# Final LayerNorm moved into the output transpose, and the GLA scores issued one step ahead

## The diff under test

In the GLA loop the score matmul and the mask product of step n+1 are issued ahead of the output matmuls of step n. At the group's end `layernorm` is no longer called; the raw R32 is transposed, and each tile of 128 tokens by 1024 features gets its mean and variance on VectorE from PSUM, is scaled and shifted on its way out of PSUM on ScalarE, and is multiplied by the gain and added to the bias on VectorE. Gain and bias are loaded once, at the start, broadcast over the partitions.

```diff
+        S.dma('sp', G2B2[:, 0, :], lno_d[0:1, :].partition_broadcast(P), writes=['g2'], sem='g2')
+        S.dma('sp', G2B2[:, 1, :], lno_d[1:2, :].partition_broadcast(P), writes=['b2'], sem='b2')
...
             for pair in range(2):
-                for tt in range(4):
-                    for hl in range(2):
...
+                steps = [(tt, hl) for tt in range(4) for hl in range(2)]
+
+                def emit_sT(tt, hl, pair=pair):
+                    nonlocal sm_pos
+                    h = pair * 2 + hl
                     tsl = slice(tt * P, (tt + 1) * P)
-                    for hl in range(2):
-                        h = pair * 2 + hl
-                        vslot = 12 + 2 * tt + (h // 2)
-                        vc0 = (h % 2) * 256
-                        qd = sm_pos % 4
-                        bsT = 4 + 2 * (sm_pos % 2)
-                        sm_pos += 1
-                        S.op('pe', lambda e, h=h, tsl=tsl, bsT=bsT: e.matmul(PSB[bsT][:, 0:P], AR[:, 4 + h, tsl], AR[:, h, tsl], start=True, stop=True),
-                             reads=ark(4 + h, h), writes=psk(bsT))
-                        S.op('dve', lambda e, qd=qd, bsT=bsT: e.tensor_tensor(SM[:, qd, :], PSB[bsT][:, 0:P], MU[:, :], ALU.mult),
-                             reads=psk(bsT) + ['mu'], writes=[('sm', qd)])
-                        for dvc in range(2):
-                            b_o = hl * 2 + dvc
-
-                            def fno(e, h=h, tsl=tsl, qd=qd, dvc=dvc, b_o=b_o, vslot=vslot, vc0=vc0, tt=tt):
-                                e.matmul(PSB[b_o][:, tsl], AR[:, vslot, vc0 + dvc * P:vc0 + (dvc + 1) * P], SM[:, qd, :], start=True, stop=False)
-                                return e.matmul(PSB[b_o][:, tsl], Sbf[:, h, dvc * P:(dvc + 1) * P], AR[:, h, tsl], start=False, stop=True)
-                            S.op('pe', fno, reads=ark(vslot, h) + [('sm', qd), ('Sbf', h)], writes=[('ps', b_o, tt)])
-                        bkv = 5 + 2 * (kv_pos % 2)
-                        kv_pos += 1
-                        S.op('pe', lambda e, h=h, tt=tt, bkv=bkv, vslot=vslot, vc0=vc0: e.matmul(
-                            PSB[bkv][:, 0:256], AR[:, 8 + tt, h * P:(h + 1) * P], AR[:, vslot, vc0:vc0 + 256], start=True, stop=True),
-                            reads=ark(8 + tt, vslot), writes=psk(bkv))
-                        S.op('dve', lambda e, h=h, tt=tt, bkv=bkv: e.scalar_tensor_tensor(
-                            Sst[:, h, :], Sst[:, h, :], TMP[:, 4 + h, tt * P + P - 1:tt * P + P], PSB[bkv][:, 0:256], ALU.mult, ALU.add),
-                            reads=[('Sst', h)] + psk(bkv) + tk(4 + h), writes=[('Sst', h)])
-                        S.op('act', lambda e, h=h: e.activation(Sbf[:, h, :], Sst[:, h, :], AF.Copy), reads=[('Sst', h)], writes=[('Sbf', h)])
+                    qd = sm_pos % 4
+                    bsT = 4 + 2 * (sm_pos % 2)
+                    sm_pos += 1
+                    S.op('pe', lambda e: e.matmul(PSB[bsT][:, 0:P], AR[:, 4 + h, tsl], AR[:, h, tsl], start=True, stop=True),
+                         reads=ark(4 + h, h), writes=psk(bsT))
+                    S.op('dve', lambda e: e.tensor_tensor(SM[:, qd, :], PSB[bsT][:, 0:P], MU[:, :], ALU.mult),
+                         reads=psk(bsT) + ['mu'], writes=[('sm', qd)])
+                    return qd
+
+                pend_qd = emit_sT(*steps[0])
+                for si, (tt, hl) in enumerate(steps):
+                    qd = pend_qd
+                    if si + 1 < len(steps):
+                        pend_qd = emit_sT(*steps[si + 1])
+                    tsl = slice(tt * P, (tt + 1) * P)
+                    h = pair * 2 + hl
+                    vslot = 12 + 2 * tt + (h // 2)
+                    vc0 = (h % 2) * 256
...
             S.labels.append(('10', S.seq))
-            layernorm(PV_LN2_G, PV_LN2_B, want_bf16=False)
-            S.labels.append(('11', S.seq))
             for tt in range(4):
                 xs = (g * 4 + tt) % 2
+                stage = TMP[:, 4 + 2 * xs:6 + 2 * xs, :].rearrange("p a b -> p (a b)")
+                skeys = tk(4 + 2 * xs, 5 + 2 * xs)
+                lk = [('lst2', xs)]
+                bks = [ps_get('A'), ps_get('A')]
                 for half in range(2):
-                    b = ps_get('A')
-
-                    def fn(e, tt=tt, half=half, b=b):
+                    bb = bks[half]
+
+                    def fn(e, tt=tt, half=half, bb=bb):
                         ins = None
                         for q in range(4):
                             c = half * 4 + q
-                            ins = e.transpose(PSB[b][:, q * P:(q + 1) * P], R32[:, c, tt * P:(tt + 1) * P], IDENT)
+                            ins = e.transpose(PSB[bb][:, q * P:(q + 1) * P], R32[:, c, tt * P:(tt + 1) * P], IDENT)
                         return ins
-                    S.op('pe', fn, reads=[('R32', half * 4 + q) for q in range(4)] + ['cst'], writes=psk(b))
-                    evac_copy(TMP[:, 4 + 2 * xs + half, :], PSB[b][:, :], reads=psk(b), writes=tk(4 + 2 * xs + half))
-                S.dma('pool', out_d[t0 + tt * P:t0 + (tt + 1) * P, :], TMP[:, 4 + 2 * xs:6 + 2 * xs, :].rearrange("p a b -> p (a b)"),
-                      reads=tk(4 + 2 * xs, 5 + 2 * xs), sem=f'out{xs}', final=True)
+                    S.op('pe', fn, reads=[('R32', half * 4 + q) for q in range(4)] + ['cst'], writes=psk(bb))
+                    S.op('dve', lambda e, xs=xs, half=half, bb=bb: e.bn_stats(LST2[:, xs, 6 * half:6 * half + 6], PSB[bb][:, :]), reads=psk(bb) + lk, writes=lk)
+                S.op('dve', lambda e, xs=xs: e.bn_aggr(LST2[:, xs, 12:14], LST2[:, xs, 0:12]), reads=lk, writes=lk)
+                S.op('act', lambda e, xs=xs: e.activation(LST2[:, xs, 14:15], LST2[:, xs, 13:14], AF.Ln, bias=LN_EPS, scale=1.0), reads=lk, writes=lk)
+                S.op('act', lambda e, xs=xs: e.activation(LST2[:, xs, 14:15], LST2[:, xs, 14:15], AF.Exp, scale=-0.5), reads=lk, writes=lk)
+                S.op('dve', lambda e, xs=xs: e.scalar_tensor_tensor(LST2[:, xs, 15:16], LST2[:, xs, 12:13], -1.0, LST2[:, xs, 14:15], ALU.mult, ALU.mult), reads=lk, writes=lk)
+                for half in range(2):
+                    S.op('act', lambda e, xs=xs, half=half, bb=bks[half], stage=stage: e.activation(
+                        stage[:, half * 512:(half + 1) * 512], PSB[bb][:, :], AF.Identity, bias=LST2[:, xs, 15:16], scale=LST2[:, xs, 14:15]),
+                        reads=psk(bks[half]) + lk, writes=[skeys[half]])
+                S.op('dve', lambda e, stage=stage: e.tensor_tensor(stage, stage, G2B2[:, 0, :], ALU.mult), reads=skeys + ['g2'], writes=skeys)
+                S.op('dve', lambda e, stage=stage: e.tensor_tensor(stage, stage, G2B2[:, 1, :], ALU.add), reads=skeys + ['b2'], writes=skeys)
+                S.dma('pool', out_d[t0 + tt * P:t0 + (tt + 1) * P, :], stage, reads=skeys, sem=f'out{xs}', final=True)
```

More of the change, by code:

```diff
@@ L189, in build_program @@
     cst_d = nc.dram_tensor("cst", [P, 384], F32, kind="ExternalInput").ap()
+    lno_d = nc.dram_tensor("lnout", [2, D], F32, kind="ExternalInput").ap()
     out_d = nc.dram_tensor("out", [SEQ, D], F32, kind="ExternalOutput").ap()
@@ L206, in build_program @@
         ONES = sb("ONES", [P, 128], BF16)
-        ONES32 = sb("ONES32", [P, 128], F32)
         PV = sb("PV", [P, NPV], F32)
@@ L211, in build_program @@
         NBG = sb("NBG", [P, 16], F32)
+        G2B2 = sb("G2B2", [P, 2, D], F32)
+        LST2 = sb("LST2", [P, 2, 16], F32)
         LST = sb("LST", [P, 2, 16], F32)
@@ L317, in build_program @@
         S.dma('sp', WA2[:, :], wa2_d[:, :], writes=['wa2'], sem='wa2')
+        S.dma('sp', G2B2[:, 0, :], lno_d[0:1, :].partition_broadcast(P), writes=['g2'], sem='g2')
+        S.dma('sp', G2B2[:, 1, :], lno_d[1:2, :].partition_broadcast(P), writes=['b2'], sem='b2')
         S.op('dve', lambda e: e.memset(ONES[:, :], 1.0), writes=['ones'])
-        S.op('dve', lambda e: e.memset(ONES32[:, :], 1.0), writes=['ones32'])
         S.op('dve', lambda e: e.memset(A17[:, :], 1.0), writes=['a17'])
@@ new lines, in do_group, with fno @@
+                pend_qd = emit_sT(*steps[0])
[7 more added lines that the diff above has]
+                    vc0 = (h % 2) * 256
+                    for dvc in range(2):
+                        b_o = hl * 2 + dvc
+                        def fno(e, h=h, tsl=tsl, qd=qd, dvc=dvc, b_o=b_o, vslot=vslot, vc0=vc0, tt=tt):
+                            e.matmul(PSB[b_o][:, tsl], AR[:, vslot, vc0 + dvc * P:vc0 + (dvc + 1) * P], SM[:, qd, :], start=True, stop=False)
+                            return e.matmul(PSB[b_o][:, tsl], Sbf[:, h, dvc * P:(dvc + 1) * P], AR[:, h, tsl], start=False, stop=True)
+                        S.op('pe', fno, reads=ark(vslot, h) + [('sm', qd), ('Sbf', h)], writes=[('ps', b_o, tt)])
+                    bkv = 5 + 2 * (kv_pos % 2)
+                    kv_pos += 1
+                    S.op('pe', lambda e, h=h, tt=tt, bkv=bkv, vslot=vslot, vc0=vc0: e.matmul(
```

(9 more changed lines are left out.)

## The program it belongs to

```python
# GLA, chunk by chunk (state S, scores masked to be causal)
o     = scores @ v + (q * exp(b)) @ S
S     = exp(b_last) * S + (k * exp(b_last - b)).T @ v
...
h = layer_norm(ALPHA * h + ff, ln2_g, ln2_b)
def layer_norm(x, g, b):
    mu  = mean(x); var = mean((x - mu) ** 2)
    return (x - mu) * rsqrt(var + 1e-5) * g + b
```

## Baseline

| what | value |
|---|---|
| time, median of 4 runs | 2076.84 us |
| the profiled execution: its own time, and its span | 2076.63 us, 2075.1 us |
| TensorE, VectorE, ScalarE busy | 76%, 36%, 42% of the span |
| chain that ended last: TensorE, VectorE, ScalarE | 63%, 14%, 11% of the span |
| four output matmuls and the state matmul of one GLA step | 235.85 to 236.66 us |
| last group: the last addition to R32 ends | 2035.33 us |
| last group: the last output copy ends | 2067.09 us |
| a load of an input tile, 512 KB, issue to landing | 4.8 us |

### Its profile

One profiled execution on the slowest core, in us unless ns is written; L12 is line 12 of the kernel. 1 busy time (PEld: TensorE's weight loads), 2 busy tenths in 40 slices (PEclk: granted clock), 3 DMA queues, 4 the chain that ended last, 5 costly groups with the idle time before them and its releaser, 6 DMA issues.

```text
span 2075.1 us, 23178 instructions; the slowest of 8 cores (2062.1 to 2075.1 us)
## 1 busy us (share of the span) xinstructions
PE 1584.6 (76%) x7092; PEld 726.8 (35%) x7092; DVE 755.3 (36%) x1320; ACT 871.9 (42%) x1509; POOL 89.2 (4%) x172
## 2 busy tenths in 40 slices
PE   1769668995679858898489985889848999768994
PEld 1234223443234423343234442334323444323442
DVE  2632334324542333422561133342255112334323
ACT  1444344323456335512437633551243775344322
POOL 0000000000000000000000000000000000000000
PEclk9899769997799969999689996999968999869997
DMA  5425427683232614686250271368625004426661
GB/s 107 69 44 103 80 41 122 122 144 100 45 68 53 130 21 74 111 148 110 81 96 1 46 132 27 72 113 145 114 81 96 1 1 82 81 41 122 121 123 41
DMA packets 27499, 171.78 MB, mean 83 GB/s; under 512 B 3169, under 2 KB 3297, under 8 KB 10482
## 3 DMA queue, kind: packets, MB, share of 16 engines
q0 software_dynamic: 24192, 160.57, 42.8%
q1 hardware_dynamic: 3186, 9.71, 1.4%
HBM read 314.06 MB, written 8.39 MB: 155 GB/s over the span
## 4 chain that ended last, share of the span: by engine, by line
PE 63%; DVE 14%; ACT 11%; issue 7%; DMA 2%; DVEq 1%; ACTq 0%; SPq 0%; POOLq 0%
PE psb L282 44%; PE psb L556 3%; PE psb L559 3%; PE psb L533 3%; PE psb L534 3%; DVE R L352 2%; DVE R L350 2%; DMA xin<-x 2%; PE psb L705 1%; ACT Rb L427 1%; ACT AR L549 1%; PE psb L419 1%; DVE SM L699 1%; ACT R L358 1%; ACT TMP L736 1%
## 5 line engine op out<-in xcount | busy, mean ns | idle before, releaser
L282 PE MATMUL psb<-AR,ws 128*128 128x512 bf16 x2048 | 467.5, 385 | 55.3 <-DVE AR L772 14.2
L282 PE MATMUL psb<-Rb,ws 128*128 128x512 bf16 x2048 | 493.7, 400 | 6.6 <-ACT TMP L771 6.6
L282 PEld LDWEIGHTS psb<-AR,ws 128*128 128x128 bf16 x2048 | 199.7, 99 | 311.4 <-issue 82.4
L282 PEld LDWEIGHTS psb<-Rb,ws 128*128 128x128 bf16 x2048 | 208.7, 102 | 277.0 <-issue 62.4
L549 ACT ACTIVATE AR<-psb 128x512 bf16<-128x512 f32 (+1 forms) x320 | 163.4, 531 | 107.3 <-PE psb L534 68.6
L771 ACT ACTIVATE TMP<-psb 128x512 f32<-128x512 f32 x128 | 73.6, 595 | 230.8 <-PE psb L282 225.7
L86 POOL DMA_DIRECT2D ws<-wstream x152 | 80.4, 530 | 1828.6 <-PE psb L282 1494.1
L556 PE MATMUL psb<-AR,V 128*128 128x512 bf16 (+1 forms) x320 | 112.8, 353 | 31.0 <-ACT AR L549 15.7
L772 DVE TENSOR_TENSOR AR<-TMP 128x512 bf16<-128x512 f32 x128 | 86.4, 691 | 132.3 <-ACT TMP L771 132.3
L533 PE MATMUL psb<-AR,KT 128*128 128x512 bf16 (+1 forms) x320 | 113.2, 354 | 11.4 <-DVE TMP L514 11.4
L534 PE MATMUL psb<-AR,KR 128*128 128x512 bf16 (+1 forms) x320 | 113.3, 354 | 0.0
(11 more groups left out here) (137 smaller groups left out, 1750.9 us busy)
## 6 DMA issues: line engine op xcount, KB each, us to landing
ws<-wstream POOLq DMA_DIRECT2D x132, 1024.0 KB, 9.4
xin<-x SPq DMA_DIRECT2D x16, 512.0 KB, 4.8
out<-TMP POOLq DMA_DIRECT2D x16, 512.0 KB, 3.6
ws<-wstream POOLq DMA_DIRECT2D x8, 768.0 KB, 6.8
ws<-wstream POOLq DMA_DIRECT2D x8, 512.0 KB, 5.0
ws<-wstream POOLq DMA_DIRECT2D x4, 800.0 KB, 7.3
TMP<-pos SPq DMA_DIRECT2D x4, 256.0 KB, 3.3
CST<-cst SPq DMA_DIRECT2D x1, 192.0 KB, 3.1
```

The source lines that it names most:

```text
L282: ins = e.matmul(ps_ap, l, r, start=(i == 0), stop=(i == n - 1))
```

## A guess before measuring

In both changed stages a chain of dependent work, not TensorE's throughput, was taken to set the end. Savings of 35 us (GLA loop) plus 20 (group ends, tail) less 5 (start) made 50 us: 2027 us predicted, between 2008 and 2047.

## Timing with the edit

New time over old: 0.9735, so faster.

The changed kernel takes 2021.0 us (median of 7 runs, 2020.1 to 2023.0) where the kernel before took 2075.2 us on the same chips (six runs); the ratio is 0.9735, 95% interval 0.9723 to 0.9747, or 55 us less. The profiled execution took 2020.1 us, its span is 2018.5 us (core 4; that of before was core 3).

A forecast was written before the change was run, and what follows sets the result against it.

The forecast's parts named there:

- The GLA step: GLA loop: without the mask wait, a step falls from 1.80 us to 1.1 to 1.2 us, saving 35 us.
- two-step cycle: GLA loop: the same head's state, two steps later, needs five matmuls (0.81 us) plus 1.4 us: 2.2 us for two steps.
- The gain of 0.62 us: GLA loop: saving claimed for each of seven gaps in each of 8 passes, giving 35 us.
- The fused output stage: Group's end: 6.9 us a tile on VectorE; 5.5 us gained at three boundaries, some 3.5 us at the tail, 20 us.
- The two broadcast loads ahead of the first input tile: Kernel start: two 512 KB loads ahead of the first input tile; one lands in 4.8 us, so 5 us lost.
- The way to a slower kernel: State holds GLA step at 1.80 us, output tile takes 9 us: 2098 us; chance of slower by over 0.2%: 0.03.

## Afterwards

### Why the prediction was right

The prediction was 2027 us, in a range of 2008 to 2047 us; measured were 2021.0 us. The main cause is the one it gave: **in the GLA loop each step no longer waits for its own mask product, which took 45 us out of 114.3 us.** Shown: in the kernel before, all 64 steps waited for the mask product, 79.2 us in all; with the scores and mask products issued a step ahead and nothing else changed, the kernel took 2033.8 us, 43 us less; and with the wait for the state taken out of the kernel before, it still took some 2072 us beside 2075.4, so the state was not what held it.

- *The GLA step falls from 1.80 us to 1.1 or 1.2 us, held by the state of the same head: 35 us.* Right in kind, and the term of the sum that was mis-sized most: 45 us. Per pass, from first to last state update, 12.98 us became 7.38 us. The two-step cycle that it worked out, 2.2 us, is what came: the two heads follow each other in 0.75 us, then the state is waited for, and the long gap is 1.32 to 1.58 us (medians). Three things make up the missing 10 us. The seven old gaps were 1.85 us on average, not 1.80 (3 us over the eight passes). The gain of 0.62 us leaves a new gap at 1.18 us, though half of the 2.2 us is 1.10 (4.5 us). And with eight steps four of the seven gaps are short and three long, 1.05 us on average, so that half of a cycle for each gap counts half a wait too many (2.6 us). That the state holds the long gaps is shown: with the output matmuls reading a constant in its place, the changed kernel took 2006.2 us, 15 us less, of which some 2 us came through a higher granted clock.
- *The fused output stage takes 6.9 us a tile in VectorE's program order, 5.5 us gained at each boundary and 3.5 us at the tail: 20 us.* Right: 6.8 us a tile, 5.8 us at each of three boundaries, 4.1 us at the tail, 21.5 us. Two small misses inside the tile cancel: from the start of the scalings to the first product it took 1.6 us (476.54 to 478.16), not 1.3, and the two products took 2.5 us (478.16 to 480.70), not 2.8. That VectorE's work sets this stage is shown: without the products of gain and bias a tile took 2.6 us and the kernel 1963.5 us. That the tiles stand one behind the other because of its program order is read from the rows: a tile's statistics begin as the last product of the tile before ends.
- *The two broadcast loads ahead of the first input tile cost 5 us.* Right in kind and near in size, but by luck: the 5 us was the 4.8 us from issue to landing of one load, taken for two that stand among others. At the start the two loads took 21.9 us (median), and the first input tile's load landed at 29.50 us instead of 24.28. Between 10 and 25 us the DMA engines of the kernel before moved 191, 212 and 173 GB/s in slices of 5 us; at their mean a further 1.05 MB takes about 5.5 us, an estimate. The first statistics started 5.2 us later in the profiled executions, and the start took 7.1 us longer over all cores. With the loads behind the input tiles, the first statistics came back to 24.8 us and the kernel took 2015.7 us.
- *The way to a slower kernel*, with the state holding the step at 1.80 us and the output tile at 9 us, met neither of its conditions: a step took 1.05 us on average and a tile 6.8 us.

### What to carry to other kernels

When a loop hands each step from one engine to another and back, issue the part that needs nothing from the step before one step ahead; what the gain will be is read from the next recurrence (the next value that one step hands to a later one, here the state), gap by gap over the pass, not from an average step. A fused stage is costed along the engine that serves it in program order, with the waits that this order puts between its operations; work that is left on that engine (here two products per tile, worth 57 us with the wait that they bring) is where the next gain lies. A constant that is needed late should be loaded behind what the start waits for.

### What was not expected

A wait that has long been met can still cost time. In the kernel before, the step that starts at 239.56 us needs a state whose copy ended at 237.93, and waits for the mask product all the same; yet with the state taken out of what the output matmuls read, gaps of 1.91 us became 1.80 us, some 3.6 us in all. The traces say why. In 264 of the 512 steps on the eight cores, TensorE's sequencer runs two wait instructions ahead of the first output matmul's weight load, one for VectorE (at 239.34) and one for ScalarE's copy (at 239.45); there the weight load starts 0.22 us after the mask product ends. In the other 248 it runs only the first, and the weight load starts 0.12 us after. With the state taken out, all 512 have one wait and 0.12 us. 33 such steps on each core, at 0.106 us each, make 3.5 us.

TensorE's granted clock was mostly 0.50, the lower of its two levels, in the GLA loop before and after. Of the 64 passes on the eight cores, 56 before and 30 after ran at 0.50 throughout, and took 13.04 and 7.60 us from first to last state update. So nearly all of the 5.6 us that a pass gained was gained at half clock; the 34 passes after that had the higher level for a part took 7.18 us.
